# Mixer inputs laid out by the host, and finer weight transfers for the last two experts

### What is the reference?

```python
h = rms_norm(x, mix_norm_g)
proj = h @ w_in                        # 1024 x 2560; columns: z (u|v 1024), q 512, k 512, v 512
g_out = rms_norm(gmlp_sgu(gelu(z), ...), gmlp_out_g)         # sgu_w: 4 x 128 x 128, masked
bias = rel_table[rel_bucket(kpos - qpos)]                     # table 32 x 4 heads
d_out = diff_attention(q, k, v, bias, lam, subln_g)
x = x + concat([g_out, d_out]) @ w_out
x = x + moe(rms_norm(x, ffn_norm_g))   # router 1024 x 32; per expert: 1024 x 2048, then 1024 x 1024
y = rms_norm(x, final_norm_g)
```

### What was edited?

The host now lays out the mixer's inputs in the order in which partitions read them: x also transposed (1 MB more to read), all gain columns in one 128 x 25 array, w_in and w_out by partition and column block, the spatial weights transposed, the bias rows picked by bucket, the router's weights permuted. On the chip the transposes of x, gains and spatial weights, the one-hot matmul and the round trip of the bias rows through HBM go. The first product waits for the transposed x by k blocks, scaled by eight VectorE instructions. The loads are in another order: w_in ahead of x, and the first placed expert units follow keys instead of the bias rows. The last two experts are loaded in pieces of 4, 4, 2, 2 and 2, 2, 1, 1, 1, 1, 2, 1, 1 units. In the closing norm two VectorE steps change places. Its core:

```diff
+    arrays = dict(
+        x_t=by_partition(inputs["x"][0].T),
+        columns=np.concatenate(columns, axis=1),
+        w_in=w_in.reshape(P, KC, 5, 512).transpose(2, 0, 1, 3),
+        w_out_gate=w_out[:, 0:4].reshape(P, 4, 2, 512).transpose(2, 0, 1, 3),
+        w_out_heads=w_out[:, 4:KC],
+        sgu_w=inputs["sgu_w"][0].transpose(2, 0, 1),
+        rel_rows=inputs["rel_bias_table"][buckets()].T,
...
-        END = ((8, 2), (10, 1), (11, 1))
+        END = ((EXPERTS - 2, 0, 4), (EXPERTS - 2, 4, 4), (EXPERTS - 2, 8, 2), (EXPERTS - 2, 10, 2),
+               (EXPERTS - 1, 0, 2), (EXPERTS - 1, 2, 2), (EXPERTS - 1, 4, 1), (EXPERTS - 1, 5, 1), (EXPERTS - 1, 6, 1),
+               (EXPERTS - 1, 7, 1), (EXPERTS - 1, 8, 2), (EXPERTS - 1, 10, 1), (EXPERTS - 1, 11, 1))
...
         def _(sp):
-            for t in range(TT):
-                sp.dma_start(x[:, t, :], x_d[:, t, :]).then_inc(x_in[t], 16)
             c = W_IN_ORDER[0]
             for n, (lo, hi) in enumerate(K_PIECES):
-                sp.dma_start(win_slot(0)[:, lo:hi, :], w_in_d[:, lo:hi, c * 512:(c + 1) * 512]).then_inc(k_in[n], 16)
...
+                sp.dma_start(win_slot(0)[:, lo:hi, :], a["w_in"][c, :, lo:hi, :]).then_inc(k_in[n], 16)
+            for t in range(TT):
+                sp.dma_start(x[:, t, :], x_d[:, t, :]).then_inc(x_in[t], 16)
+            sp.dma_start(win_slot(1), a["w_in"][W_IN_ORDER[1]]).then_inc(win_in[1], 16)
+            sp.dma_start(sgu_t, a["sgu_w"]).then_inc(sgu_in, 16)
...
-            sp.wait_ge(rel_loaded, 16)
-            for job in at_start[:6]:
+            sp.wait_ge(kq_done, 2)
+            sp.dma_start(win_slot(0), a["w_in"][W_IN_ORDER[3]]).then_inc(win_in[0], 16)
+            for job in at_start[:2]:
                 load_placed(sp, *job)
...
-            e = EXPERTS - 1
-            for n, (k, count, unit) in enumerate(MAIN[:2]):
+            for e, k, count in END:
                 sp.wait_ge(units_used, used_by(e - 1, k + count - 1))
...
-            act.dma_start(vec_rows[0:8, :], a["mix_norm_g"].rearrange("l (k p) -> (l k) p", p=P)).then_inc(vec_in, 16)
...
+            act.dma_start(vec_cols[:, :], a["columns"]).then_inc(vec_in, 16)
+            for n, (lo, hi) in enumerate(K_PIECES):
+                act.dma_start(feat_t[:, lo:hi, :], a["x_t"][:, lo:hi, :]).then_inc(x_t_in[n], 16)
...
-            act.wait_ge(rel_made, 1)
-            s.activation(rel_row, ps[0:HEADS, 5, 0:REL], ACT.Copy).then_inc(rel_row_ready, 1)
-            act.wait_ge(rel_row_ready, 1)
-            act.dma_start(rel_scratch, rel_row).then_inc(rel_stored, 16)
-            act.wait_ge(rel_stored, 16)
-            act.dma_start(rel_rev, bass.AP(rel_scratch.tensor, 1, [[1, P], [REL, HEADS], [1, TOKENS]])).then_inc(rel_loaded, 16)
...
+            act.dma_start(rel_rev, bass.AP(a["rel_rows"].tensor, 1, [[1, P], [REL, HEADS], [1, TOKENS]])).then_inc(rel_loaded, 16)
...
+            for n, (lo, hi) in enumerate(K_PIECES):
+                dve.wait_ge(x_t_in[n], 16)
+                for k in range(lo, hi):
+                    v.tensor_scalar(feat_t[:, k, :], feat_t[:, k, :], mix_g[:, k:k + 1], None, ALU.mult).then_inc(feat_ready, 1)
...
-            pe.wait_ge(consts, 1)
-            pe.wait_ge(vec_in, 64)
-            turn(ps[:, 4, 0:VR], vec_rows[:, :], VR).then_inc(vec_turned, 1)
-            for n in range(4):
-                t = n // 2
-                if n % 2 == 0:
-                    pe.wait_ge(x_in[t], 16)
-                for c in range(4):
-                    k = 4 * (n % 2) + c
-                    last = turn(ps[:, n, c * P:(c + 1) * P], x[:, t, k * P:(k + 1) * P])
-                last.then_inc(x_turned, 1)
-            keep_warm(6, 8)
-
-            pe.wait_ge(feat_ready, 3)
             for k in range(KC):
...
-                if k == 2:
-
-                    pe.wait_ge(rel_in, 32)
-                    mm(ps[0:HEADS, 5, 0:REL], rel_table, onehot_sb, start=True, stop=True).then_inc(rel_made, 1)
-                if k == 4:
-                    pe.wait_ge(feat_ready, 4)
...
-            pe.wait_ge(sgu_in, 16)
-            pe.wait_ge(vec_ready, 1)
-            for gr in range(GROUPS):
-                last = turn(ps[:, 4, gr * P:(gr + 1) * P], sgu_raw[:, gr, :])
-            last.then_inc(sgu_turned, 1)
...
+            last_residual(0, 0)
+            last_residual(0, 1)
+            last_residual(1, 0)
+            last_half_mean(0)
+            last_residual(1, 1)
+            last_half_mean(1)
```

More of the change, by code:

```diff
@@ L41, with buckets @@
 REL = 384
-def bucket_onehot():
-    rel = np.arange(REL) - (TOKENS - 1)
+def buckets():
+    rel = REL - TOKENS - np.arange(REL)
     side = BUCKETS // 2
@@ L52, in bucket_onehot, with laid_out, by_partition @@
                    * np.float32(side - exact)).astype(np.int32)
-    bucket = np.where(rel > 0, side, 0) + np.where(n < exact, n, np.minimum(far, side - 1))
-    return (np.arange(BUCKETS)[:, None] == bucket[None, ::-1]).astype(np.float32)
+    return np.where(rel > 0, side, 0) + np.where(n < exact, n, np.minimum(far, side - 1))
+def laid_out(inputs):
+    def by_partition(w, k=KC):
+        return w.reshape(k, P, -1).transpose(1, 0, 2)
+    w_in, w_out = by_partition(inputs["w_in"][0]), by_partition(inputs["w_out"][0])
+    permuted = (KC // W1_ROWS, P, W1_ROWS)
+    columns = [inputs["mix_norm_g"][0].reshape(KC, P).T, inputs["gmlp_out_g"][0].reshape(4, P).T,
+               inputs["diff_subln_g"][0].reshape(1, P).T, inputs["sgu_b"][0].reshape(GROUPS, P).T,
+               inputs["ffn_norm_g"][0].reshape(permuted).transpose(1, 0, 2).reshape(P, KC)]
+    arrays = dict(
[6 more added lines that the diff above has]
+        rel_rows=inputs["rel_bias_table"][buckets()].T,
+        lam_rows=np.concatenate([inputs[name].reshape(1, QK) for name in ("lambda_q1", "lambda_k1", "lambda_q2", "lambda_k2")]),
+        router_w=inputs["router_w"][0].reshape(permuted + (EXPERTS,)).transpose(1, 0, 2, 3).reshape(P, KC, EXPERTS))
+    return {name: np.ascontiguousarray(v) for name, v in arrays.items()}
 W1_HOME, W2_HOME, SLAB, ATTN, H, SINGLE, TEMPS = 0, 8, 12, 18, 20, 21, RING
@@ L94, in hybrid_block_kernel @@
     ds = bass.ds
-    rel_scratch = nc.dram_tensor("rel_scratch", (HEADS, REL), f32, kind="Internal").ap()
     x_d = a["x"].rearrange("b (t p) d -> p (b t) d", p=P)
     out_d = out.rearrange("b (t p) d -> p (b t) d", p=P)
-    w_in_d = a["w_in"].rearrange("l (k p) n -> p (l k) n", p=P)
-    w_out_d = a["w_out"].rearrange("l (k p) n -> p (l k) n", p=P)
-    router_w_d = a["router_w"].rearrange("l (v p r) n -> p (l v) (r n)", p=P, r=W1_ROWS)
     w1_d = a["w_mlp1"].rearrange("l e (v p r) n -> (l e) p v (r n)", p=P, r=W1_ROWS)
@@ L182, in hybrid_block_kernel @@
         gate_u = spare[:, 0:TT * GM].rearrange("p (t n) -> p t n", t=TT)
-        sgu_raw = gate_u[:, 0, :].rearrange("p (g j) -> p g j", g=GROUPS)
         ln_g, ln_b = h[:, 0, 0:GM], h[:, 0, GM:2 * GM]
@@ L199, in hybrid_block_kernel @@
         b1_parts = sb("b1_parts", [3 * EXPERTS, 2 * D], bf16)
[L201 to L207, removed]
+        vec_cols = sb("vec_cols", [P, 25])
+        mix_g, ffn_g = vec_cols[:, 0:8], vec_cols[:, 17:25]
         gmlp_g, subln_g, sgu_b = vec_cols[:, 8:12], vec_cols[:, 12:13], vec_cols[:, 13:17]
-        lam_rows = spare[0:1, H_PARTS + P:H_PARTS + P + 4 * QK].rearrange("p (n q) -> p n q", n=4)
-        lam_work = spare[0:1, H_PARTS + P + 4 * QK:H_PARTS + P + 5 * QK + 8]
+        lam_rows = spare[0:1, H_PARTS:H_PARTS + 4 * QK].rearrange("p (n q) -> p n q", n=4)
+        lam_work = spare[0:1, H_PARTS + 4 * QK:H_PARTS + 5 * QK + 8]
         neg_lam = sb("neg_lam", [P, 1])
@@ L256, in hybrid_block_kernel @@
         k_in = [sem(f"k_in{n}") for n in range(len(K_PIECES))]
-        vec_in, rel_in, sgu_in, lam_in, ln_in = sem("vec_in"), sem("rel_in"), sem("sgu_in"), sem("lam_in"), sem("ln_in")
+        x_t_in = [sem(f"x_t_in{n}") for n in range(len(K_PIECES))]
+        vec_in, mask_ready, sgu_in, lam_in, ln_in = sem("vec_in"), sem("mask_ready"), sem("sgu_in"), sem("lam_in"), sem("ln_in")
         router_in, b1_in, late_in = sem("router_in"), sem("b1_in"), sem("late_in")
-        rel_stored, rel_loaded, stored = sem("rel_stored"), sem("rel_loaded"), sem("stored")
+        rel_loaded, stored = sem("rel_loaded"), sem("stored")
         unit_in = [sem(f"unit_in{unit}") for unit in range(RING + 1)]
         main_in = [sem(f"main_in{n}") for n in range(len(MAIN))]
-        END = ((8, 2), (10, 1), (11, 1))
-        end_in = [sem(f"end_in{n}") for n in range(2)]
-        ffn_in = sem("ffn_in")
+        END = ((EXPERTS - 2, 0, 4), (EXPERTS - 2, 4, 4), (EXPERTS - 2, 8, 2), (EXPERTS - 2, 10, 2),
+               (EXPERTS - 1, 0, 2), (EXPERTS - 1, 2, 2), (EXPERTS - 1, 4, 1), (EXPERTS - 1, 5, 1), (EXPERTS - 1, 6, 1),
+               (EXPERTS - 1, 7, 1), (EXPERTS - 1, 8, 2), (EXPERTS - 1, 10, 1), (EXPERTS - 1, 11, 1))
+        end_in = {job[:2]: sem(f"end_in{job[0]}_{job[1]}") for job in END if job[1] not in (0, 4, 8)}
```

(110 more changed lines are left out.)

### What does the profiler show before the change?

How to read it: one execution, slowest core, us unless ns; L and a number is a source line. 1 busy time by engine, 2 the same in 40 slices (tenths; PEclk the granted TensorE clock), 3 DMA queues, 4 the chain that set the end, 5 groups by cost and what they waited for, 6 DMA issues and landing times.

```text
span 1047.0 us, 13456 instructions
## 1 busy us (share of the span) xinstructions
PE 975.4 (93%) x5713; PEld 411.6 (39%) x5713; DVE 208.2 (20%) x592; ACT 155.6 (15%) x271; POOL 24.4 (2%) x24
## 2 busy tenths in 40 slices
PE   9999999999999999989899898989899998898996
PEld 7654543333333333333333333333333333333332
DVE  1163542111111111101111111101111111110112
ACT  2043311111111111101111101101111110110113
POOL 0700000000000000000000000000000000000000
PEclk9999989999999999999999999999998999999998
DMA  9989579999999999999999999999999999999992
GB/s 322 356 348 388 181 303 381 424 425 429 428 433 438 423 437 425 436 429 433 433 429 437 427 436 426 436 429 434 434 427 435 426 427 434 433 428 436 428 426 95
DMA packets 29676, 422.80 MB, mean 404 GB/s; under 512 B 3101, under 2 KB 4434, under 8 KB 12274
## 3 DMA queue, kind: packets, MB, share of 16 engines
q1 hardware_dynamic: 28280, 421.03, 95.3%
q10 hardware_dynamic: 1370, 1.38, 0.5%
HBM read 421.35 MB, written 1.05 MB: 403 GB/s over the span
## 4 chain that ended last, share of the span: by engine, by line
PE 58%; DMA 39%; ACT 1%; DVE 1%; issue 1%; ACTq 0%; SPq 0%; DVEq 0%
DMA ring<-in_w_mlp 38%; PE ps L1308 32%; PE ps L1327 9%; PE ps L1098 3%; PE ps L1175 3%; PE ps L1355 2%; PE ps L1260 2%; PE ps L1029 2%; PE ps L1067 1%; PE ps L1082 1%; PE ps L1160 1%; ACT v_sb L624 1%; PE ps L1198 1%; PE ps L1251 0%; DMA spare<-in_sgu_b 0%
## 5 line engine op out<-in xcount | busy, mean ns | idle before, releaser
L1308 PE MATMUL ps<-ring,v_sb 128*64 128x512 f32 x2040 | 463.9, 611 | 34.0 <-DMA ring<-in_w_mlp 33.4
L1308 PEld LDWEIGHTS ps<-ring,v_sb 128*64 128x64 f32 x2040 | 156.0, 141 | 325.3 <-issue 318.6
L1327 PE MATMUL ps<-ring,v_sb 128*64 128x512 f32 x1024 | 226.8, 595 | 21.3 <-ACT v_sb L624 21.3
L974 DVE COPY pick_now<-pick 96x64 bf16 (+1 forms) x31 | 5.9, 192 | 686.5 <-PE ps L1308 686.5
L1327 PEld LDWEIGHTS ps<-ring,v_sb 128*64 128x64 f32 x1024 | 70.3, 137 | 157.1 <-issue 128.2
L620 ACT ACTIVATE feat_t<-feat_t 128x512 f32<-128x512 f32 x32 | 20.1, 630 | 478.7 <-DVE feat_t L920 478.7
L1355 PE MATMUL ps<-y_sb,scatter 64*128 64x512 f32 x256 | 63.6, 615 | 0.2 <-ACT y_sb L626 0.2
L1260 PEld LDWEIGHTS ps<-hot,spare 128*128 128x128 bf16 x1488 | 52.0, 118 | 23.6 <-issue 23.6
L1260 PE MATMUL ps<-hot,spare 128*128 128x64 bf16 x1488 | 55.3, 198 | 0.0
L626 ACT ACTIVATE y_sb<-ps 128x512 f32<-128x512 f32 x32 | 19.1, 597 | 230.0 <-PE ps L1327 230.0
L620 ACT ACT_TABLE_LOAD x32 | 41.1, 1283 | 8.3 <-DVE n_extra L962 7.7
(11 more groups left out here) (198 smaller groups left out, 434.9 us busy)
## 6 DMA issues: line engine op xcount, KB each, us to landing
ring<-in_w_mlp SPq DMA_DIRECT2D x78, 4096.0 KB, 20.1
ring<-in_w_mlp SPq DMA_DIRECT2D x41, 1024.0 KB, 10.7
ring<-in_w_mlp SPq DMA_DIRECT2D x15, 2048.0 KB, 16.4
ring<-in_w_in SPq DMA_DIRECT2D x4, 2048.0 KB, 17.3
ring<-in_w_out SPq DMA_DIRECT2D x1, 2048.0 KB, 17.3
ring<-in_w_out SPq DMA_DIRECT2D x2, 1024.0 KB, 6.1
x_sb<-in_x SPq DMA_DIRECT2D x2, 512.0 KB, 3.9
ring<-in_w_in SPq DMA_DIRECT2D x1, 1024.0 KB, 9.0
```

What stands on the lines that cost most here:

```text
L1308: last = mm(up_ps[64 * j:64 * j + 64, i, :], gathered_t[:, k, :], up_cols(weights, i, j), start=False, stop=(k == U1 - 1))
L1327: last = mm(y_ps[64 * j:64 * j + 64, :], act_t[:, 2 * i + b, 64 * j2:64 * j2 + 64], units(unit)[:, at + 512 * j:at + 512 * j + 512], start ...
```

### How fast was the old version?

| | |
|---|---|
| median of 3 runs | 1050.25 us (1049.08 to 1051.46) |
| profiled execution: time / span | 1049.18 us / 1047.0 us |
| PE busy | 975.4 us, 93% of the span |
| HBM read | 421.35 MB, 403 GB/s over the span |
| chain that ended last | PE 58%, DMA 39% |
| x: 2 transfers of 512 KB | 3.9 us from issue to landing |
| first blocks of w_in: 2 transfers of 256 KB | 5.9 us from issue to landing |
| w_in blocks: 4 transfers of 2048 KB | 17.3 us from issue to landing |
| expert weights: 78 transfers of 4096 KB | 20.1 us from issue to landing |

### Did it help?

New time over old: 0.996, so close to no change.

The changed kernel takes 1045.53 us (median of 17 runs, 1042.93 to 1048.68) against 1050.06 us for the kernel before in the same comparisons (17 runs, 1047.94 to 1053.52). The ratio is 0.996 with a 95% interval of 0.9951 to 0.997, so 3.2 to 5.1 us are gone, 4.5 by the medians. The forecast was 7.4 us.

What follows compares the result with a forecast made beforehand. Bounds: TensorE in the mixer, with DMA short of ring space, then the expert-weight stream; TensorE sets the last 37 us. Terms 4.6 + 0.73 + 1.67 = 7.0, plus 0.4, make 7.4: 1050.25 - 7.4 = 1042.8 us, between 1040.0 and 1046.8.

Steps and rivals of the forecast that it cites:

- the stream lacks space in the ring: Mixer: the expert-weight stream restarts when the mixer frees its buffers, so a 7.0 us earlier mixer end moves the whole stream.
- the start and the length of the first product: Mixer start: first product starts at about 6.3 us, winning 4.6 us; the one-hot matmul leaves TensorE's path, 0.73 us.
- the one-hot matmul of 0.73 us: Mixer, TensorE's path: this matmul is removed, winning 0.73 us.
- the megabyte more to read: Mixer loads: the extra 1 MB costs 2.4 us of DMA time at 431 GB/s, but nothing while ring space lacks.
- these 4.80 us: Mixer start, 6.13 to 10.93 us: transposes of x and filler products leave TensorE's path; 4.6 of the 4.80 won.
- The spatial weights: Mixer, 39.94 to 41.61 us: their turning on TensorE and the copy behind it go, winning 1.67 us.
- One to one: Weight stream after the mixer: stream and end move by as many microseconds as the mixer ends earlier, 7.0 us.
- The end: Last 37 us: TensorE, not transfers, sets them; finer pieces bring little, with the closing norm's exchanged steps 0.4 us.
- The 0.25 us wait: Last expert: the second half waited only 0.25 us for its weights, so finer pieces bring little.
- The strongest way to the other side: Competing starting loads eat the mixer's 7 us and late pieces cost some 2 us: 1052.5 us; chance of slower 0.04.
- Its 1 MB pieces: Last expert, in the slower case: the pieces land late behind one another and cost some 2 us.

### Why the forecast had the direction and the mechanism, and was too high

**The main cause.** TensorE reaches the values' product at 37.1 us instead of 41.6, because work ahead of it is gone, and the stream of expert weights carries this lead to the end. The prediction said so: the stream lacks space in the ring until the mixer frees it, so it starts earlier by what the mixer wins. It is shown by the changed kernel with 4.37 us of filler put back on TensorE ahead of the values' product: 1050.02 us against 1049.49, ratio 1.0002 (0.999 to 1.0015). Every load of the change was in it, and the gain was gone. So the larger packets of the new layouts are not what makes the kernel faster, and the stream is not faster either: from 400 to 850 us it moves 431 GB/s before the change and 432 after.

**The step that failed: the start and the length of the first product.** The prediction had it start 4.6 us earlier, at its old speed and without the one-hot matmul of 0.73 us, and called the megabyte more to read free of cost. That makes 5.33 us; measured are 2.83, since the product starts 3.8 us earlier (7.11 us instead of 10.93) and then takes 16.2 us from start to end instead of 15.2. Of the 2.5 us that are missing, 0.8 lie in the start and 1.7 in the length. The second copy of x, another megabyte, is not read while ring space lacks, but at the very start, when the first product can't go on without it. The busy time by stretch, first of the kernel before, then of the changed one:

```profile
2.00:5.00 3.00, 2.74 (x13) 1.65 (x11) 0.00 (x0) 1.80 (x3) 0.93 (x5) 1.00 0.93 342
```

```profile
2.00:5.00 3.00, 2.46 (x13) 1.58 (x11) 0.15 (x1) 1.49 (x2) 0.94 (x5) 1.00 0.94 190
8.00:9.00 1.00, 1.00 (x3) 0.77 (x3) 0.35 (x1) 0.00 (x0) 0.00 (x0) 0.50 1.09 457
```

The DMA engines are as busy (0.94 and 0.93) but move 190 GB/s instead of 342 from 2 to 5 us. What flies there are the first pieces of w_in and of x transposed and 128 short rows of gains, against whole rows of x before; with x itself first again the rate was 328 GB/s at a share of 0.85. Which of the small loads lowers it was not tried one by one. VectorE's own timeline shows the result: the first scaling starts at 6.61 us, that of blocks 2 and 3 at 11.62.

```profile
6.61 0.35 DVE L672 TENSOR_SCALAR feat_t<-feat_t,vec_cols 128x256 f32<-128x256 f32 x1 [2.00 <-DMA feat_t<-in_x_t]
8.46 0.35 DVE L672 TENSOR_SCALAR feat_t<-feat_t,vec_cols 128x256 f32<-128x256 f32 x1 [1.50 <-DMA feat_t<-in_x_t]
11.62 0.61 DVE L672 TENSOR_SCALAR feat_t<-feat_t,vec_cols 128x256 f32<-128x256 f32 x2 [2.80 <-DMA feat_t<-in_x_t]
```

Two things seem to share the lost time, and the run with more filler products shows that only one of them costs. TensorE idles 2.65 us after its filler products, and the granted clock is then 0.50 (1.2 GHz), as the row of 8 to 9 us shows: single matmuls take 634 ns instead of 379. The Trainium skill (TensorE: Matmul & The Clock Gate, "What's actually happening") says that the throttled clock is the default and that activity releases it; the trace agrees here, with the fall after an idle time, 1.00 again from 11 us on with TensorE busy since 7.11, and no fall when filler products cover the gap. In the routing of tokens it also fell without an idle time (the rows stand further down), and there the measurement decides. But with 20 more filler products (one traced execution) the clock stayed at 1.00, TensorE waited for the features of block 2 until 12.17 us instead, and the product ended at 23.22 us against 23.29. The load sets that end: what is gained on the clock is lost in the wait for the data.

The order of the loads is 1.0 us of it, and not the rest. With x transposed on the queue of w_in and ahead of it, and 8 more filler products, the features were there earlier and w_in was late (block 4 at 14.65 us); the product ended at 22.27 us, 1.0 us earlier than in the changed kernel and 1.5 later than the prediction's terms make it (20.79). The Trainium skill (DMA: Bandwidth & Descriptors, "Issuing engines are not separate DMA queues") says that transfers from all queues run on the same 16 engines and interleave; the trace agrees, since moving a load between the two queues mainly changed which operand came late. Whether the extra megabyte itself or the low rate of the small first pieces makes the remaining delay was not tried apart.

The clearest measure of this step is the changed kernel with x turned on TensorE again: the product ended at 22.10 us, 1.2 us earlier than with x read transposed, and the time was 1043.02 us, ratio 0.9938 (0.9918 to 0.9959) against the kernel before. The times alone do not part it from the changed kernel, whose interval is 0.9951 to 0.997; the start of the values' product does, 35.92 us against 37.10. So reading x transposed is not what made the gain. With the transposes kept, the product starts at 7.80 us instead of 10.93: they start 1.39 us earlier, since TensorE no longer idles until four small vectors have landed at 6.0 us, and they take 2.18 us instead of 3.86 (one takes 273 ns instead of 421 and its weight load 140 instead of 230, with the granted clock 1.00 in both; why was not tried apart). The prediction took these 4.80 us for work that only the transposed copy could remove.

**The spatial weights** were forecast at 1.67 us and brought 1.68: from the start of the queries' product to that of the values' it takes 13.81 us instead of 15.49.

**One to one.** The lead is 4.5 us at the values' product, 4.7 at the v half's (54.54 against 59.25), 4.8 at the first issue of expert weights after the routing (132.44 against 137.28) and 4.8 where the stream of weights holds TensorE in the chain of waits (407.31 against 412.15). The medians differ by 4.5 us. From that first issue to this hold it is 274.9 us in both, and 275.0 to 276.6 in the six other traced kernels, which have a hold at the same place (405.75 to 413.62 us): the stream hands a lead on within 0.6 us in all but one of them.

**The end.** The prediction gave 0.4 us for the finer pieces and the exchanged steps of the closing norm, and said that TensorE, not the transfers, sets the last part. The pieces alone, put into the kernel before, made it 1049.1 us against 1049.49, ratio 0.9997 (0.9983 to 1.0011), nothing that can be seen. The kernel with the 4.37 us of filler had them too and gained nothing that can be seen. The 0.25 us wait on which part of the 0.4 rested was absent also in the changed kernel with the coarse pieces of before (13.95 us for the last expert's up weights in one piece), so it does not take the finer pieces to be rid of it. From the end of the last expert's matmuls to the end of the span it is 10.8 us instead of 11.1 in the traces, with one VectorE step of the closing norm at 1.08 us instead of 1.41; that exchange was not timed alone.

**The spread between executions.** In the two traces the lead grows from 4.8 us at 407 to 6.3 at the end. Those last 1.5 us can't be put down to the change: from the hold at 407 us (412 before) to the end it is 634.9 us before and 633.4 in the changed kernel's trace, the fastest of its 17 executions, but 635.3 to 635.9 in all six other traces. Another part of the spread lies in the routing of tokens. From the router's first product to the first issue of expert weights behind the routing, the eight traced executions took 12.1 us at a mean granted clock of 0.86 (three of them), 13.0 to 13.2 at 0.74 or 0.75 (three, the kernel before and the changed one among them) and 14.6 at 0.65 (two). The kernel before, then x turned on TensorE, then x transposed on the queue of w_in with 8 more filler products:

```profile
123.90:137.30 13.40, 12.38 (x111) 9.61 (x112) 11.04 (x43) 5.43 (x10) 0.00 (x0) 0.75 0.45 158
```

```profile
118.00:130.30 12.30, 11.01 (x111) 8.94 (x112) 10.07 (x41) 5.43 (x10) 0.00 (x0) 0.86 0.48 173
```

```profile
118.40:133.10 14.70, 13.68 (x110) 10.27 (x111) 11.25 (x43) 5.43 (x10) 0.00 (x0) 0.65 0.39 144
```

So one trace can differ from the next by 2.5 us there, and the longer it takes, the lower the clock; that speaks for comparing medians, and traces by their marks ahead of the routing. What makes the clock fall earlier or later, and the rest of the 4 to 6 us between the runs of one kernel, stays open.

**The strongest way to the other side** named the right thing, loads that compete from the start, and priced it too high: it was to eat all 7 us, and it ate 2.5. Its 1 MB pieces were to cost the last expert some 2 us, and no wait for them appears: the up weights are worked through in 13.95 us without a pause. Its sum is also a little off: 1050.25 and 2 make 1052.3 us, not 1052.5.

### What carries over to other kernels?

Price an extra load by when it is needed, not by what the DMA engines do on average: the prediction took a megabyte as free because later, around 110 us, the DMA share is 0.39, but it is read in the first 15 us, where the share is near 1 and the first product waits for it. Before moving a small transform off TensorE, ask whether it is the work or the wait in front of it that costs; here the wait for four vectors went while the transposes stayed, and the first product ended 1.2 us earlier than with x read transposed. When a stream waits for ring space, what the compute ahead of it wins came out at the end here one to one, and an equal amount of filler put back is a cheap proof of it.

### What did the runs show of the hardware?

The rate at the start was very different with different loads in flight: 190 GB/s and 342 GB/s with the DMA engines equally busy. And the granted clock fell in a place where TensorE had no idle time at all. In the changed kernel with 40 filler products ahead of the values' product, the profile has TensorE busy without a pause from 117.8 to 131.4 us, and in the middle of it the clock goes from 1.00 to 0.50 (busy time by stretch):

```profile
123.00:126.00 3.00, 3.00 (x28) 2.93 (x26) 2.08 (x5) 1.07 (x4) 0.00 (x0) 1.00 0.59 175
127.00:131.00 4.00, 4.00 (x19) 3.12 (x19) 2.56 (x9) 1.76 (x4) 0.00 (x0) 0.50 0.50 172
```

What TensorE does there are small products of the router and the routing. Between 121 and 132 us, in the routing of tokens, the changed kernel with x transposed on the queue of w_in and 8 more filler products has the first of these rows (busy time by stretch):

```profile
121.00:132.00 11.00, 9.98 (x82) 7.39 (x83) 8.24 (x38) 4.26 (x7) 0.00 (x0) 0.55 0.37 139
148.00:160.00 12.00, 11.26 (x48) 3.83 (x50) 2.08 (x8) 2.36 (x3) 0.00 (x0) 0.86 0.88 347
```

TensorE is busy for 9.98 of 11 us at a mean clock of 0.55, so mostly at the lower of the two levels (0.50, 1.2 GHz), and the mean is 0.86 from 148 us. The kernel was 0.9 us ahead of the changed one at the values' product (36.18 against 37.10) and in this execution took 1047.55 us, its slowest of four; its routing took 14.6 us against 13.1 in the changed kernel's trace.
